# First attention: the dilated heads' q and k projected feature-major, pair by pair, between 24 steps

### What is the reference?

```python
h = _rmsnorm(x, mix_pre_g[l])
qkv = h @ w_qkv[l]                          # 2304 columns: 512, 128, 128, 512, 512, 512
qa, ka, va, qb, kb, vb = jnp.split(qkv, QKV_SPLITS, axis=-1)
qa = _apply_axial_rope(_rmsnorm(qa, q_norm_g[l]), ang_row, ang_col)   # 8 heads of 64
ka = _apply_axial_rope(_rmsnorm(ka, k_norm_g[l]), ang_row, ang_col)   # 2 heads, shared
out_a = _gqa_dense_blocked(qa, ka, va)
qb, kb = _apply_rope(qb, ang_1d), _apply_rope(kb, ang_1d)             # 8 heads each
out_b = _dilated_mixture(qb, kb, vb)        # softmax(q k * scale + log(count)), masked
x = x + _rmsnorm(concatenate([out_a, out_b]) @ w_out[l], mix_post_g[l])
```

### What was edited?

The dilated values are projected ahead of the attention (four whole slabs). The dilated q and k become eight units, one for each pair's q or k: 128 columns of the weights, projected feature-major into bank 0 by two half slabs (steps 3j+1 and 3j+2), multiplied there by the cosines, turned by a product with a permutation matrix that exchanges the halves of each head (step 3j+3), multiplied by the sines, added on GpSimd and split into high and low. The transposes of these heads and the token-major rotations go. Scores use two pairs of banks in all 32 steps and are issued one step ahead; so are the probabilities' transposes' two banks. The grouped pairs' value products take both heads in one matmul. The q and k of the grouped heads, and v, are first copied out of PSUM. The ring keeps four of its six slots while the dilated values lie in the other two, and the scale of 0.125 for dilated scores moves into the pass that adds the log of the counts.

```diff
-QKV_GROUPS = [(0, 512), (512, 256), (768, 512), (1280, 512), (1792, 512)]
+QKV_GROUPS = [(0, 512), (512, 256), (1792, 512)]
+S_UNIT = S_QKV + 10
 STEPS = 32
-HALVES = [2, 1, 1, 1] * 3 + [2, 1] + [0] * 18
+UNITS = 8
...
         def score_bank(k, e):
-            return bank[2 + e if k >= STEPS // 2 and k % 2 else 4 + e]
+            return bank[2 + e if k % 2 else 4 + e]
...
 GpSimd:
+            normalise(0)
+            for k in range(STEPS + 1):
+                if k + 1 < STEPS:
+                    normalise(k + 1)
+                j = k // 3 - 1
+                if k % 3 == 0 and 0 <= j < UNITS:
+                    unit_sum(j)
+                if k % 3 == 1 and 0 <= j < UNITS:
+                    unit_low(j)
+                if k % 3 == 2:
+                    lows(done, slabs_cast(k))
+                    done = slabs_cast(k)
+                if k % 4 == 2 and k >= 6:
+                    out_low((k - 6) // 4)
...
 ScalarE:
+            act.wait_ge(kss_done, 1)
+            act.activation(k_root, k_ss, ACT.Sqrt, bias=EPS, scale=1.0 / HD).then_inc(krt_done, 1)
+            act.wait_ge(swap_in, 48)
+            act.activation(swap_r[:, :], swap_sb[:, :], ACT.Copy).then_inc(swap_ready, 1)
+            highs(S_UNIT)
...
+            def unit_raw(j):
+                act.wait_ge(w_used, S_UNIT + j + 1)
+                if j > 0:
+                    act.wait_ge(unl_done, j)
+                act.activation(u_hi[:, :], bank[0][:, :], ACT.Copy).then_inc(uh_done, 1)
...
             for k in range(STEPS + 1):
+                if k + 1 < STEPS:
+                    exponent(k + 1, 0)
+                    exponent(k + 1, 1)
+                j = k // 3
+                if k % 3 == 2 and j < UNITS:
+                    unit_raw(j)
+                if k % 2 == 0 and k >= 2:
+                    low_rows(k // 2 - 1)
                 if k < STEPS:
+                    probs_high(k, 0)
+                    probs_high(k, 1)
+                if k % 3 == 1 and 1 <= j <= UNITS:
+                    unit_high(j - 1)
+                if k % 4 == 1 and k >= 5:
+                    out_high((k - 5) // 4)
+                if k % 3 == 0:
                     highs(slabs_cast(k))
...
 VectorE:
+            def unit_cos(j):
+                dve.wait_ge(uh_done, j + 1)
+                dve.tensor_tensor(u_lo[:, :], bank[0][:, :], f32(u_hi[:, :]), ALU.subtract)
+                dve.tensor_tensor(u_cos[j][:, :], bank[0][:, :], cos_t[:, :], ALU.mult).then_inc(uc_done, 1)
+            def unit_sin(j):
+                dve.wait_ge(ur_done, j + 1)
+                dve.tensor_tensor(u_sin[:, :], bank[0][:, :], sin_t[:, :], ALU.mult).then_inc(us_done, 1)
...
+            for k in range(STEPS + 1):
                 if k + 1 < STEPS:
                     row_maxima(k + 1)
+                if k % 3 == 2 and k // 3 < UNITS:
+                    unit_cos(k // 3)
+                if k % 3 == 0 and 1 <= k // 3 <= UNITS:
+                    unit_sin(k // 3 - 1)
+                if k + 1 < STEPS:
+                    inverse_sums(k + 1)
                 if k < STEPS:
+                    probs_low(k, 0)
+                    probs_low(k, 1)
+                if k % 2 == 0 and k >= 2:
+                    out_sum(k // 2 - 1)
...
 TensorE:
+            for q in range(3):
+                value_slab(q)
             pe.wait_ge(qk_ready, NC)
+            pe.wait_ge(kv_evac, NC)
             for m in range(4):
                 turn_unit(m, lambda c: qa_tok[:, c, cols(m)])
+            value_slab(3)
...
+            def unit_half(j, half):
+                if half == 0:
+                    ready(S_UNIT + j)
+                    if j > 0:
+                        pe.wait_ge(us_done, j)
+                for k in range(4 * half, 4 * half + 4):
+                    ins = three(bank[0][:, :], slab(S_UNIT + j, k, KD, P), x_part(k), k == 0, k == KD - 1)
+                if half == 1:
+                    ins.then_inc(w_used, 1)
+            def unit_swap(j):
+                pe.wait_ge(uc_done, j + 1)
+                pe.matmul(bank[0][:, :], swap_r[:, :], u_hi[:, :], start=True, stop=False)
+                pe.matmul(bank[0][:, :], swap_r[:, :], u_lo[:, :], start=False, stop=True).then_inc(ur_done, 1)
+
+            scores(0)
+            for k in range(STEPS + 1):
                 if k + 1 < STEPS:
                     scores(k + 1)
+                if k % 2 == 0 and k >= 2:
+                    values(k // 2 - 1)
+                if k % 3 and k // 3 < UNITS:
+                    unit_half(k // 3, k % 3 - 1)
+                if k % 3 == 0 and 1 <= k // 3 <= UNITS:
+                    unit_swap(k // 3 - 1)
+                if k < STEPS:
+                    turn_probs(k, 0)
+                    turn_probs(k, 1)
```

More of the change, by code:

```diff
@@ L188, in on @@
             return t
[L190 to L205, removed]
@@ L220, in score_k @@
-        def score_k(pair):
[L221 to L225, removed]
+        qa_hilo = [on(f"qa_hilo{m}", [2, SEQ], 4 * m, F32R) for m in range(4)]
+        ka_hilo = [on(f"ka_hilo{g}", [2, SEQ], 16 + 4 * g, F32R) for g in range(2)]
+        unit_hilo = [on(f"unit_hilo{u}", [2, SEQ], kb, F32R) for u, kb in enumerate((24, 28, 94.5, 98.5))]
@@ new lines, in build @@
+        u_hi, u_lo = on("u_hi", [SEQ], 32, F32R), on("u_lo", [SEQ], 34, F32R)
+        u_sin, u_sum = on("u_sin", [SEQ], 32), on("u_sum", [SEQ], 34)
+        u_cos = [on(f"u_cos{u}", [SEQ], kb) for u, kb in enumerate((24, 28, 94.5, 98.5, 16, 20, 24, 28))]
+        cos_t, sin_t = on("cos_t", [SEQ], 36), on("sin_t", [SEQ], 38)
+        va_hilo = on("va_hilo", [NC, 2, P], 40, F32R)
+        o4_hilo = on("o4_hilo", [2, SEQ], 40, F32R)
+        qa_tok = on("qa_tok", [NC, SEQ], 44)
+        q_sq = on("q_sq", [2, SEQ], 52)
@@ new lines, in build @@
+        kv_tok, k_sq, ka_tok = on("kv_tok", [NC, 256], 56), on("k_sq", [NC, P], 60), on("ka_tok", [NC, 256], 62)
+        axial = on("axial", [2, 2, NC, HD], 66)
+        t_cos, t_sin = on("t_cos", [SEQ], 70), on("t_sin", [SEQ], 72)
+        qk_gain = on("qk_gain", [2, HD], 74)
+        pt_hi = on("pt_hi", [2, 2, NC, 256], 44, F32R)
+        pt_lo = on("pt_lo", [2, 2, NC, 256], 60, F32R)
+        probs = [on(f"probs{i}", [2, SEQ], 76 + 4 * i) for i in range(3)]
+        rope1_sb = on("rope1_sb", [NC, P], 80)
@@ new lines, in build, with values_b, unit_home @@
+        o_low, o_sum = on("o_low", [SEQ], 88), on("o_sum", [2, SEQ], 90)
+        swap_r, swap_sb = on("swap_r", [P], 94, F32R), on("swap_sb", [P], 32)
+        log_cnt = at("log_cnt", [NC, SEQ], F32, gains_at)
+        vb_hilo = [at(f"vb_hilo{i}", [2, 8, P], F32R, ring_at + 4 * SLAB * (RING * i + RING - 2)) for i in range(2)]
+        def values_b(j, h):
+            return vb_hilo[j // 2][:, j % 2, h, :]
+        def unit_home(j):
+            return (unit_hilo + ka_hilo + unit_hilo[0:2])[j]
@@ L227, in head_out @@
+        def score_q(pair):
+            t = qa_hilo[pair] if pair < 4 else unit_home(2 * (pair - 4))
+            return t[:, 0, :], t[:, 1, :]
+        def score_k(pair):
+            t = ka_hilo[pair // 2] if pair < 4 else unit_home(2 * (pair - 4) + 1)
+            return t[:, 0, :], t[:, 1, :]
         def head_out(pair):
-            t = (oa_hi, oa_lo) if pair < 2 else (xt_hi, xt_lo)
-            return t[0][:, pair, :], t[1][:, pair, :]
+            if pair < 5:
+                t = qa_hilo[pair] if pair < 4 else o4_hilo
+                return t[:, 0, :], t[:, 1, :]
+            return xt_hi[:, pair, :], xt_lo[:, pair, :]
@@ L418, in score_bank, with turned_t_bank @@
         def score_bank(k, e):
-            return bank[2 + e if k >= STEPS // 2 and k % 2 else 4 + e]
+            return bank[2 + e if k % 2 else 4 + e]
         def probs_of(k):
-            return probs[k % 2] if k < STEPS // 2 else probs[(k - STEPS // 2 + 2) % 3]
-        def turned_t_bank(k, e):
-            return bank[1] if k >= STEPS // 2 and e else bank[6]
+            return probs[k % 3]
+        def turned_t_bank(e):
+            return bank[1] if e else bank[6]
         def unit(u):
             if u < 4:
[L433 to L437, removed]
+                return bank[4 + u], score_q(u), True
+            return bank[u], score_k(2 * (u - 4)), False
         def gate_up_banks(f):
@@ L510, in _ @@
                     sp.dma_start(qk_gain[:, 1, :], k_norm_g.broadcast_to([P, HD])).then_inc(tabs1_in, 16)
-                    sp.dma_start(log_cnt[:, :, :], log_count).then_inc(tabs1_in, 16)
+            for j in range(UNITS):
+                c0 = (KB if j % 2 else QB) + P * (j // 2)
+                load(s, [KD, P], wq[:, :, c0:c0 + P])
+                s += 1
+                if j == 1:
+                    sp.dma_start(swap_sb[:, :], swap).then_inc(swap_in, 16)
+                    sp.dma_start(cos_t[:, :], rope_t[:, 0, :]).then_inc(swap_in, 16)
+                    sp.dma_start(sin_t[:, :], rope_t[:, 1, :]).then_inc(swap_in, 16)
+                    sp.dma_start(log_cnt[:, :, :], log_count).then_inc(count_in, 16)
```

(162 more changed lines are left out.)

150 lines of the change are left out of this document (48 added, 102 removed).

### Where does the old version spend its time?

One profiled execution on the slowest core, in us unless ns is written; L12 is line 12 of the kernel. 1 busy time (PEld: TensorE's weight loads), 2 busy tenths in 40 slices (PEclk: granted clock), 3 DMA queues, 4 the chain that ended last, 5 costly groups with the idle time before them and its releaser, 6 DMA issues.

```text
span 2236.4 us, 24997 instructions
## 1 busy us (share of the span) xinstructions
PE 2125.9 (95%) x10184; PEld 1749.9 (78%) x10184; DVE 736.6 (33%) x1279; ACT 787.9 (35%) x1433; POOL 900.5 (40%) x460
## 2 busy tenths in 40 slices
PE   5999999797778899999999999999999999999998
PEld 5888888676567788888878888888888888888886
DVE  2111101655562411110235755322122575532212
ACT  3222312344463322221334443332233444333222
POOL 2544444246332244444334433344433443334442
PEclk9999999999788899999999999999999999999999
DMA  4333322311002233332332222223333222223331
GB/s 142 103 96 102 94 94 95 105 57 38 20 1 76 76 96 102 94 94 96 107 114 76 75 68 70 88 90 100 95 105 108 79 72 66 76 85 95 95 95 75
DMA packets 231394, 190.97 MB, mean 85 GB/s; under 512 B 6384, under 2 KB 192240, under 8 KB 230896
## 3 DMA queue, kind: packets, MB, share of 16 engines
q1 hardware_dynamic: 231280, 189.37, 27.5%
HBM read 187.25 MB, written 2.10 MB: 85 GB/s over the span
## 4 chain that ended last, share of the span: by engine, by line
PE 88%; DVE 6%; ACT 3%; issue 1%; DMA 1%; SPq 0%; ACTq 0%; DVEq 0%
PE bank L1489 28%; PE bank L1490 27%; PE bank L1491 27%; PE bank L1483 3%; PE bank L1717 2%; PE bank L1836 1%; DVE pt_lo L1210 1%; ACT pt_hi L802 1%; DVE xn L1034 1%; ACT junk L688 1%; DVE xn L1055 1%; DVE x_tok L1037 1%; DVE xt_lo L1063 1%; DMA w_raw<-in_ffn_w_up 0%; DMA log_cnt<-tab_log_count 0%
## 5 line engine op out<-in xcount | busy, mean ns | idle before, releaser
L591 POOL TENSOR_TENSOR w_lo<-w_raw,w_hi 128x1024 fp32r<-128x1024 f32 x326 | 788.1, 2428 | 1044.1 <-ACT w_hi L668 1043.1
L1489 PE MATMUL bank<-xt_hi,w_hi 128*128 128x512 f32 (+1 forms) x1376 | 531.3, 386 | 15.3 <-DVE xt_lo L1063 14.9
L1491 PE MATMUL bank<-xt_hi,w_lo 128*128 128x512 f32 (+1 forms) x1376 | 527.9, 384 | 0.0
L1490 PE MATMUL bank<-xt_lo,w_hi 128*128 128x512 f32 (+1 forms) x1376 | 527.8, 384 | 0.0
L668 ACT ACTIVATE w_hi<-w_raw 128x1024 fp32r<-128x1024 f32 x326 | 341.8, 1053 | 268.3 <-DMA w_raw<-in_ffn_w_down 144.4
L1489 PEld LDWEIGHTS bank<-xt_hi,w_hi 128*128 128x128 f32 x1376 | 261.3, 190 | 66.8 <-DVE xt_lo L1063 16.0
L1491 PEld LDWEIGHTS bank<-xt_hi,w_lo 128*128 128x128 f32 x1376 | 261.0, 190 | 50.2
L1490 PEld LDWEIGHTS bank<-xt_lo,w_hi 128*128 128x128 f32 x1376 | 261.5, 190 | 49.1
L1489 PE MATMUL bank<-w_hi,xt_hi 128*128 128x512 f32 (+1 forms) x608 | 240.2, 395 | 0.6
L1491 PE MATMUL bank<-w_hi,xt_lo 128*128 128x512 f32 (+1 forms) x608 | 234.1, 385 | 0.0
L1490 PE MATMUL bank<-w_lo,xt_hi 128*128 128x512 f32 (+1 forms) x608 | 234.0, 385 | 0.0
(11 more groups left out here) (279 smaller groups left out, 2906.6 us busy)
## 6 DMA issues: line engine op xcount, KB each, us to landing
w_raw<-in_w_in SPq DMA_DIRECT2D x132, 512.0 KB, 3.6
w_raw<-in_ffn_w_down SPq DMA_DIRECT2D x44, 512.0 KB, 3.5
w_raw<-in_ffn_w_gate SPq DMA_DIRECT2D x43, 512.0 KB, 3.7
w_raw<-in_ffn_w_up SPq DMA_DIRECT2D x43, 512.0 KB, 3.7
w_raw<-in_w_out SPq DMA_DIRECT2D x24, 512.0 KB, 3.6
w_raw<-in_w_branch SPq DMA_DIRECT2D x24, 512.0 KB, 3.4
w_raw<-in_w_qkv SPq DMA_DIRECT2D x16, 512.0 KB, 3.6
x_tok<-in_x SPq DMA_DIRECT2D x4, 512.0 KB, 7.5
```

Source lines behind the costliest of these rows:

```text
L591: pool.tensor_tensor(lo_slots[i], raw_slots[i], f32(hi_slots[i]), ALU.subtract).then_inc(lo_ready, 1)
L1489: pe.matmul(out_ap, ah, bh, start=first, stop=False)
L1490: pe.matmul(out_ap, ah, bl, start=False, stop=False)
L1491: return pe.matmul(out_ap, al, bh, start=False, stop=last)
```

### How fast was the old version?

| what | before |
|---|---|
| time, median of 3 runs (lowest, highest) | 2236.51 us (2235.33, 2237.92) |
| time of the profiled execution | 2238.31 us |
| span of that execution in the profile | 2236.4 us |
| TensorE matmul busy, share of the span | 2125.9 us, 95% |
| VectorE, ScalarE, GpSimd busy | 736.6, 787.9, 900.5 us |
| TensorE share of the chain that ended last | 88% |

### Did it help?

The kernel needs nearly the same time, 0.45% less.

| what | before | after |
|---|---|---|
| time, median of 5 runs each (lowest, highest) | 2237.92 us (2235.33, 2240.97) | 2227.66 us (2227.32, 2229.26) |
| ratio, 95% interval | | 0.9955 [0.9940, 0.9969] |
| span of the profiled execution | 2236.4 us | 2225.5 us |
| last part of the low half of x ahead of the attention stage (chain) | 413.70 us | 415.24 us |
| first scores | 469.53 us | 463.71 us |

The kernel became faster by 0.45%, some 10 us, where 21 us had been forecast. The stage from the first scores to the output projection fell only from 222.3 to 216.7 us (691.80 - 469.53 and 680.43 - 463.71). The other half came ahead of the first scores: counted from the last low part of x, they came 48.5 us later instead of 55.8.

A forecast was written before the change was run, and what follows sets the result against it. Handing round between engines was taken as the attention's bound: 154 us for 24 steps, 39 for the last eight and 7 for filling and draining make 200 instead of 221, about 21 saved; 2216 us predicted, range 2194 to 2236.

The forecast's parts named there:

- What bounds the kernel there: In the attention no engine is full; handing round between engines bounds it, with value products 9.7 us, two steps, apart.
- The first scores near 469 us: Start of attention: still near 469 us, since VectorE's q rotations come first and ScalarE's third values cast waits behind their sums.
- 6.4 us for a step with units: Attention steps with half slabs between them: about 6.4 us a step from the queues' order, 154 us for 24.
- 4.85 us for each of the last eight steps: Last eight attention steps: they cost what they did before the change, 4.85 us each, 39 us.
- 7 us for filling and draining: Attention stage: filling and draining add 7 us to the steps' time.
- The strongest way to the other side: Units' chain through bank 0 stalls VectorE every third step: 7.5 us a step over 24, about 2242 us; slower: 0.15.
- After the attention nothing changes: After the attention: nothing changes much, as its output product still finds four slabs cast.

### Why was the prediction right in direction and wrong in size?

The measured outcome, 10.3 us, is a small gain left over from larger terms. The main cause of its size is the place of the value products, right behind the transposes of the step just ahead: with the products, and the handling of their results, one step later, the changed kernel took 2199.9 us instead of 2227.66, so this place costs 27.8 us. In the last 16 steps it is one step closer than before the change, counted from the scores; in the first 16 the kernel before had the products as close, so there the cost is not a loss against it, but a gain left unused. Of the 10.3 us that remained, about half is a wait at the start: with that wait alone taken out of the kernel before, the time fell by 4.9 us, and with it alone put back into the changed kernel, the time rose by 5.3 us.

The forecast failed in its price per step. From the first scores to the output projection 200 us were forecast and 216.7 measured. At the rates measured below, 24 steps with units make some 161 us where 154 were forecast, and the last eight some 48 where 39 were forecast. The 5.8 us by which the first scores came earlier, and which the forecast did not have, hide a third of this: without them the gain would have been about 5 us, so that half of the gain came from a cause that the prediction did not name.

How the steps changed, from one inverse sum on VectorE to another in the traces (us):

| steps | before | after | after, products one step later | the same, one pair of score banks in the first 16 steps |
|---|---|---|---|---|
| 0 to 15 | 119.8 | 93.9 | 76.7 | 84.8 |
| 15 to 25 | 56.7 | 73.9 | 61.4 | 61.4 |
| 25 to 31 | 29.2 | 36.3 | 34.7 | 34.7 |

- **What bounds the kernel there.** The prediction took the handing round between engines as the bound, not TensorE's work. Right: after the change too, TensorE was busy 12.80 us of 20 in the last steps, and the chain there went through TensorE, ScalarE and VectorE.
- **The first scores near 469 us.** Wrong, they came at 463.71, and the miss happened to help. The prediction priced the rotations of q, and ScalarE's third cast for the values behind their sums, and passed over a part of the change that the shortened diff leaves out: the 1 MB table of the logs of the counts left the group of tables that the rotation of q waits for. The table's piece of the chain was 8.70 us; the one that took its place is 4.42. The other reasoning held: that third cast came only behind the rotations, and its slab's low part was ready at 448.1 us.
- **6.4 us for a step with units.** Too low. The prediction named the wait of each value product for the step right before it, and still priced a step at 6.4. Up to step 25 it was 6.7 on average (167.8 us for 25 steps): 6.3 up to step 15, with the grouped heads, and 7.4 from there on, with the dilated ones. With the products one step later it was 5.5 (138.1 us), so the wait was the right mechanism, priced too low. What makes the dilated steps dearer was not tried by itself. Two things are seen there: both heads' maxima come ahead of either exponential, and most value products take 3.78 us at a granted clock of 0.50, where one at full clock takes 2.10.
- **4.85 us for each of the last eight steps.** This is the step that failed most. The figure was read from the kernel before, on the ground that these steps cost what they did. There a value product used probabilities that were a step older. The change brought it, and every step's transposes and inverse sums, one step closer to where the probabilities are made. Measured: 6.05 us a step for the last six (36.3 us), against 4.86 before. The rate had been carried over from a loop with another distance between producer and user. Moving the value products alone returns 1.6 us of the 7.1 lost there. The cause of the rest stays open: no run changed the order of the other operations by itself. The trace shows one new wait in that place. VectorE used to take a step's inverse sums one turn after its maxima and now takes them right behind, and it stands idle 7.9 us ahead of five of them, waiting for the exponentials (643 to 680 us), where it had been idle 0.1 us ahead of six (653 to 688 us).
- **7 us for filling and draining.** This held: at 6.7 and 6.05 us, 32 steps make some 209.5 of the 216.7 us, and some 7 are left.
- **The strongest way to the other side**, the units' chain on the in-order VectorE, that is, the projection of a dilated pair's q or k between the steps, was the wrong culprit. With VectorE's order changed, its idle time ahead of the units' operations fell from 31.4 to 0.1 us, and the kernel took 2228.1 us where it had taken 2227.66.
- **After the attention nothing changes.** Right: from the output projection to the second FFN it took 54.0 us before and 53.4 after.

The change with its products one step later is worth 37.8 us (2199.9 us against 2237.72). Of these, 4.9 are the table's wait. With one pair of score banks instead of two in the first 16 steps, 7.3 us were lost again. The remaining 25 us or so belong together to the place of the half slabs, the scores' earlier place in the queue, the later place of the products in the first 16 steps and the rotation that left the token-major path; these were not told apart.

The Trainium skill, "Perfetto Trace Analysis", section Optimization Strategy, advises to find the gaps on the engine that should be full, and the instruction whose semaphore ends them. In this case that led to the place: the changed kernel has 41.3 us of gaps ahead of the value products, ended by one subtraction on VectorE, and 3.3 us with the products one step later. The same section says that gaps which repeat can mean too few buffers. Here a second pair of banks was worth 7 us, in 16 steps, and the place of the products in the queues 28 us, so the order came first.

### What carries over to other kernels?

When a loop over several engines is rearranged, ask of each product how many steps old its operands are, before and after: a rate per step read from the old loop holds only while that distance stays. Here an operation moved right behind its producer closed a ring, in which each value product waited over ScalarE and VectorE for the one before it, and then taking another wait off VectorE did not move the time; one more step of distance, with buffers already there, took 28 us off. And look through a diff for loads that leave a shared wait: a table needed only 16 steps later had cost 4.9 us at the start.

### What did the runs show that had not been expected?

The gaps ahead of the value products came with a second cost, a lower clock. Two value products of 16 matmuls of 256 columns each, in the windows that cover them in the kernel after (busy us of PE, PEld, DVE, ACT and POOL, then granted clock, DMA share and GB/s):

```profile
585.60:589.40 3.80, 3.80 (x17) 3.80 (x18) 2.46 (x5) 1.20 (x3) 2.54 (x2) 0.50 0.00 0
...
598.90:601.00 2.10, 2.10 (x17) 2.10 (x18) 1.32 (x5) 0.64 (x2) 1.03 (x1) 1.00 0.00 0
```

The first began at 585.59 us after TensorE had stood idle 2.93 us, and took 3.78 us at a granted clock of 0.50, the lower level of 1.2 GHz; the second began at 598.88 us after 1.54 us of idle time and took 2.10 us at 1.00, the upper level of 2.4 GHz. The idle time just ahead does not decide it by itself: the last product, at 676.76 us, had waited 1.41 us and still took 3.68. Over the attention the mean of one such matmul fell from 414 to 345 ns when the products were issued one step later and the idle time ahead of them went.

The matmuls of 512 columns start 0.43 us apart at the lower of the two levels (1.2 GHz) and 0.23 us at the upper one (2.4 GHz). The Trainium skill, "TensorE: Matmul & The Clock Gate", section "Wait — 56ns, not 53.3ns?", gives 426.7 and 215.7 ns for matmuls of 512 columns back to back. The lower level agrees with the trace; the upper one reads some 6% longer here.

In these executions the stage before the attention ended 1.5 us later after the change than before it (415.24 and 413.70 us), though nothing was changed there; the profile shows the fourth load of x issued at 4.46 instead of 4.16 us, and no run told where the rest came from. In four further kernels whose code is the same up to there as after the change it ended between 413.51 and 416.67 us, so these 1.5 us lie within the 3.2 us by which executions with the same code differ.
